# ConvFFN: eight rolling chunk slots, down projection spread over the next group's steps, convolution in two column parts

### What is the reference?

```python
D_MODEL = 1024; SEQ = 2048; DEPTH = 2; CTX_LEN = 256; D_FF = 2816

def dwconv3(x, w):
    xp = jnp.pad(x, ((0, 0), (1, 1), (0, 0)))
    return xp[:, :-2] * w[0] + xp[:, 1:-1] * w[1] + xp[:, 2:] * w[2]

def conv_ffn(h, w_up, conv_w, w_down):
    u = dwconv3(h @ w_up, conv_w)
    a, bval = u[..., :D_FF], u[..., D_FF:]
    return (jax.nn.silu(a) * bval) @ w_down

def reference(...):
    for l in range(DEPTH):
        ...
        hf = modulate(rmsnorm(lat, norm2[l]), m_lat[:, 3], m_lat[:, 4])
        lat = lat + m_lat[:, 5][:, None, :] * conv_ffn(hf, w_up[l], w_conv_ffn[l], w_down[l])
        if not last:
            ...
            hfc = modulate(rmsnorm(cx, norm2[l]), m_ctx[:, 3], m_ctx[:, 4])
            cx = cx + m_ctx[:, 5][:, None, :] * conv_ffn(hfc, w_up[l], w_conv_ffn[l], w_down[l])
    return rmsnorm(lat, final_norm)
```

### What does the change do?

`big` now holds eight chunk slots, used in rotation, in place of four chunk slots and two slots of down-projection weights; the groups are four of four chunks and two of three. The down projection of a group is cut into its (tile, output block) pieces, and these are spread over the steps of the next group; the additions are spread between the convolution instructions. Each convolution and product is done in two column parts that run across both segments (a two-column gap of zeros separates them), and Silu likewise. The weights of the down projection come chunk by chunk into six slots in `mreg`, `KTt` and `ytp`.

```diff
@@ plan of the ConvFFN @@
+F0 = [0, 258, 770, 1282, 1794]
+FEND = NT + 2
+GROUPS = [[0, 1, 2, 3], [4, 5, 6, 7], [8, 9, 10, 11], [12, 13, 14, 15], [16, 17, 18], [19, 20, 21]]
+
+
+def parts_of(l):
+    return [[0, 1, 2], [3, 4]] if l < DEPTH - 1 else [[1, 2], [3, 4]]
+
+
+def downs_of(l):
+
+
+    where = {}
+    for g in range(1, len(GROUPS)):
+        spots = [(g, jj, p) for jj in range(len(GROUPS[g])) for p in range(2)][1:]
+        todo = [(g - 1, ti, dch) for ti in full_tiles(l) for dch in range(8)]
+        for n, s in enumerate(spots):
+            where[s] = todo[n * len(todo) // len(spots):(n + 1) * len(todo) // len(spots)]
+    return where
+
+
+def split_over(items, n):
+    return [items[i * len(items) // n:(i + 1) * len(items) // n] for i in range(n)]
+
+
 BRIN = [0, 1, 2, 3, 4, 5, 6, 7, 8, 9]
 BROFF = [(0, 4), (4, 2), (6, 2), (8, 2)]
 
 
 def plan():
 
-    ring, tf, rs, tb, mh, yt = Slots(4), Slots(2), Slots(2), Slots(2), Slots(6), Slots(2)
+    ring, tf, rs, tb, mh, yt, wd = Slots(4), Slots(2), Slots(2), Slots(2), Slots(6), Slots(2), Slots(6)
 
     def norm(l, w, ti):
         for k in range(8):
...
@@ -434,10 +454,10 @@
         latT = sb("latT", [128, 8, SEQ], F32)
         cxT = sb("cxT", [128, 8, CTX], F32)
         hT = sb("hT", [128, 8, NT], BF16)
-        big = sb("big", [128, 8, NT], BF16)
-        pbuf = sb("pbuf", [128, 2, NT], BF16)
+        big = sb("big", [128, 8, FEND], BF16)
+        pbuf = sb("pbuf", [128, 2, FEND], BF16)
         KTt = sb("KTt", [128, NT], BF16)
-        Vt = sb("Vt", [128, 18, 128], BF16)
+        Vt = sb("Vt", [128, 19, 128], BF16)
         cbt = sb("cbt", [128, NCB], BF16)
         identf = sb("identf_sb", [128, 128], F32)
         smalls = sb("smalls_sb", [128, NS], F32)
...
         stage = big[:, :, :].rearrange("p a b -> p (a b)").bitcast(F32)
         bigf = big[:, :, :].rearrange("p a b -> p (a b)")
-        xcs = big[:, 0:4, :].rearrange("p a b -> p (a b)").rearrange("p (t k s c) -> p t k s c", t=18, k=2, s=2)
-        xp = big[:, 0:2, :].rearrange("p a b -> p (a b)").rearrange("p (t c) -> p t c", t=18)
-        ca = KTt[:, :]
+        xcs = bigf[:, 0:9216].rearrange("p (t k s c) -> p t k s c", t=18, k=2, s=2)
+        xp = bigf[:, 0:4608].rearrange("p (t c) -> p t c", t=18)
         cb2 = Vt[:, :, :].rearrange("p t c -> p (t c)")
         ost = stage[:, 0:8192].rearrange("p (z s d) -> p z s d", z=2, s=4)
 
-        def wslot(g):
-            return big[:, 4 + 2 * (g % 2):6 + 2 * (g % 2), :].rearrange("p a b -> p (a b)")[:, 0:GSZ * 1024]
+        mflat = mreg[:, :, :].rearrange("p a b -> p (a b)")
+
+        def wdn_at(l, j):
+            i = wdp.slot[("wdn", l, j)]
+            if i < 3:
+                return mflat[:, i * 1024:(i + 1) * 1024]
+            return KTt[:, (i - 3) * 1024:(i - 2) * 1024] if i < 5 else ytp[:, :, :].rearrange("p a b -> p (a b)")
+
+        def hid(j):
+            return big[:, j % 8, :]
+
+        def fcols(ti):
+            return slice(F0[ti], F0[ti] + CW[ti])
+
+        def ffn_end(part):
+
+            return 1280 if part == 0 else FEND
 
         def br_in(kk, ti):
             return big[:, kk, cols(ti)] if kk < 8 else pbuf[:, kk - 8, cols(ti)]
@@ -627,6 +661,15 @@
                     mm(bk[:, 0:CW[ti]], [(wo[:, dch * 128:(dch + 1) * 128], y)]).then_inc(
                         *up(acc_done, ("ob", l, c, ti, dch),
                             frees=([("yt", l, c, ti)] + ([("wout", l, c)] if last else [])) if dch == 7 else []))
+
+            def down(l, g, ti, dch):
+                js = GROUPS[g]
+                done = ti == 4 and dch == 7
+                bk = claim("dp", l, g, ti, dch)
+                for j in js:
+                    pe.wait_ge(at("wdn", l, j), at("hid", l, j, 1))
+                mm(bk[:, 0:CW[ti]], [(wdn_at(l, j)[:, dch * 128:(dch + 1) * 128], hid(j)[:, fcols(ti)]) for j in js]).then_inc(
+                    *up(acc_done, ("dp", l, g, ti, dch), frees=[x for j in js for x in (("wdn", l, j), ("hid", l, j))] if done else []))
 
             for gi in range(5):
                 st = stage[:, (gi % 2) * 4096:(gi % 2 + 1) * 4096].rearrange("p (t d) -> p t d", t=4)
@@ -778,21 +821,19 @@
 
                 for ti in full:
                     sums(l, 1, ti)
-                for g in range(NGRP):
-                    njj = min(GSZ, NFF - g * GSZ)
-                    for jj in range(njj):
-                        j = g * GSZ + jj
-                        for ti in full:
-                            proj(("ua", l, j, ti), ("wup", l, j), 0, ti)
-                            proj(("ub", l, j, ti), ("wup", l, j), 1, ti, last=(ti == full[-1]))
-                    w = wslot(g).rearrange("p (j c) -> p j c", j=GSZ)
-                    for ti in full:
-                        for dch in range(8):
-                            bk = claim("dp", l, g, ti, dch)
-                            pe.wait_ge(at("wdn", l, g), at("hid", l, g * GSZ + njj - 1))
-                            mm(bk[:, 0:CW[ti]], [(w[:, jj, dch * 128:(dch + 1) * 128], big[:, jj, cols(ti)]) for jj in range(njj)]).then_inc(
-                                *up(acc_done, ("dp", l, g, ti, dch),
-                                    frees=[("wdn", l, g)] if dch == 7 and ti == full[-1] else []))
+                where = downs_of(l)
+                for g, js in enumerate(GROUPS):
+                    for jj, j in enumerate(js):
+                        for p, tis in enumerate(parts_of(l)):
+                            late = split_over(where.get((g, jj, p), []), len(tis))
+                            for ti, downs in zip(tis, late):
+                                proj(("ua", l, j, ti), ("wup", l, j), 0, ti)
+                                proj(("ub", l, j, ti), ("wup", l, j), 1, ti, last=(ti == full[-1]))
+                                for d in downs:
+                                    down(l, *d)
+                for ti in full:
+                    for dch in range(8):
+                        down(l, len(GROUPS) - 1, ti, dch)
 
             for ti in range(1, 5):
                 sums(DEPTH, 0, ti)
@@ -918,20 +959,25 @@
 
                 for ti in full:
                     norm(l, 1, ti)
+                def silu(j, p):
+                    c = slice(F0[full[0]] if p == 0 else 1280, ffn_end(p))
+                    act.wait_ge(at("cv", l, j, 0, p))
+                    e.activation(out=hid(j)[:, c], in_=hid(j)[:, c], func=AF.Silu).then_inc(*up(silu_done, ("sl", l, j, p)))
+
                 for j in range(NFF):
-                    for ti in full:
-                        if j:
-                            act.wait_ge(at("cva", l, j - 1))
-                        evac(pbuf[:, 0, cols(ti)], bank("ua", l, j, ti)[:, 0:CW[ti]], ("ua", l, j, ti), ("uas", l, j, ti))
-                        if j:
-                            act.wait_ge(at("cvb", l, j - 1))
-                        evac(pbuf[:, 1, cols(ti)], bank("ub", l, j, ti)[:, 0:CW[ti]], ("ub", l, j, ti), ("ubs", l, j, ti))
-                    act.wait_ge(at("cva", l, j))
-                    e.activation(out=ca[:, lo:hi], in_=ca[:, lo:hi], func=AF.Silu).then_inc(*up(silu_done, ("sl", l, j)))
+                    for p, tis in enumerate(parts_of(l)):
+                        for n, ti in enumerate(tis):
+                            for half, u in enumerate(("ua", "ub")):
+                                if j:
+                                    act.wait_ge(at("cv", l, j - 1, half, 0 if ti < 2 else 1))
+                                evac(pbuf[:, half, fcols(ti)], bank(u, l, j, ti)[:, 0:CW[ti]], (u, l, j, ti), (u, l, j, ti, "sb"))
+                            if n == 0 and (p or j):
+                                silu(j if p else j - 1, 1 - p)
+                silu(NFF - 1, 1)
 
             for ti in range(1, 5):
                 norm(DEPTH, 0, ti)
-                act.wait_ge(at("dp", DEPTH - 1, NGRP - 1, 4, 7))
+                act.wait_ge(at("dp", DEPTH - 1, len(GROUPS) - 1, 4, 7))
                 if ti > 2:
                     act.wait_ge(at("out", ti - 2))
                 for k in range(8):
@@ -1099,31 +1145,64 @@
 
                 for ti in full:
                     norm(l, 1, ti)
-                for g in range(NGRP):
-                    njj = min(GSZ, NFF - g * GSZ)
-                    for jj in range(njj):
-                        j = g * GSZ + jj
-                        if j:
-                            dve.wait_ge(at("hid", l, j - 1))
-                        for ti in full:
-                            dve.wait_ge(at("uas", l, j, ti))
-                        conv3(l, ca, pbuf[:, 0, :], _off["wcf"][0] + (l * 44 + j) * 3, ("cva", l, j))
-                        for ti in full:
-                            dve.wait_ge(at("ubs", l, j, ti))
-                        conv3(l, cb2, pbuf[:, 1, :], _off["wcf"][0] + (l * 44 + 22 + j) * 3, ("cvb", l, j))
-                        dve.wait_ge(at("sl", l, j), at("cvb", l, j))
```

(119 more changed lines are left out.)

### What did one profiled run look like?

One profiled execution on the slowest core, in us unless ns is written; L12 is line 12 of the kernel. 1 busy time (PEld: TensorE's weight loads), 2 busy tenths in 40 slices (PEclk: granted clock), 3 DMA queues, 4 the chain that ended last, 5 costly groups with the idle time before them and its releaser, 6 DMA issues.

```text
span 4047.0 us, 49944 instructions; the slowest of 8 cores (4026.7 to 4047.0 us)
## 1 busy us (share of the span) xinstructions
PE 3207.5 (79%) x15381; PEld 1382.5 (34%) x15660; DVE 1968.5 (49%) x2539; ACT 1483.8 (37%) x2622; POOL 476.5 (12%) x518
## 2 busy tenths in 40 slices
PE   3379578878888887887777677899988887888885
PEld 2135222222444433443332334222233332333332
DVE  0502512111556568777777404211146667777775
ACT  2323466667211124222223314788821113222224
POOL 0000210100233220000000001000023331000000
PEclk7599889999989888998988898999989998999996
DMA  8352111210110122111110341000011112111102
GB/s 188 61 151 57 39 32 27 37 32 16 26 33 17 33 41 40 27 27 27 26 17 1 73 135 35 6 1 1 1 33 33 33 33 48 32 32 32 32 5 83
DMA packets 56700, 162.08 MB, mean 40 GB/s; under 512 B 5888, under 2 KB 6912, under 8 KB 54912
## 3 DMA queue, kind: packets, MB, share of 16 engines
q0 software_dynamic: 26784, 95.56, 13.6%
q1 hardware_dynamic: 29664, 63.31, 5.1%
HBM read 246.02 MB, written 8.39 MB: 63 GB/s over the span
## 4 chain that ended last, share of the span: by engine, by line
PE 61%; DVE 14%; DMA 11%; issue 7%; ACT 4%; POOL 2%; DVEq 0%; ACTq 0%; SPq 0%; POOLq 0%; another core or an unknown queue 0%
PE ps L566 60%; DMA ring<-wbr 3%; DMA mreg<-dftl 3%; DMA ring<-wmod 3%; DVE tf L974 2%; DVE Vt L1012 2%; DVE KTt L1012 2%; DVE Vt L1015 2%; ACT pbuf L840 2%; DMA big<-x 1%; DVE tf L1070 1%; DVE tb L986 1%; DVE latT L1081 1%; POOL tf L1156 1%; DVE KTt L1009 1%
## 5 line engine op out<-in xcount | busy, mean ns | idle before, releaser
L566 PE MATMUL ps<-hT,ring 128*128 128x512 bf16 (+1 forms) x6296 | 1424.5, 380 | 128.1 <-DMA ring<-win 61.0
L566 PEld LDWEIGHTS ps<-hT,ring 128*128 128x128 bf16 x6416 | 642.4, 101 | 830.4 <-issue 186.1
L903 ACT ACTIVATE mreg<-ps 128x512 bf16<-128x512 f32 (+1 forms) x1168 | 626.5, 592 | 199.8 <-PE ps L566 199.0
L566 PE MATMUL ps<-big 128*128 128x512 bf16 (+1 forms) x1552 | 351.0, 387 | 187.3 <-DVE big L1115 183.4
L566 PE MATMUL ps<-mreg,cbt 128*128 128x512 bf16 (+1 forms) x1168 | 453.2, 388 | 14.3 <-issue 7.0
L566 PE MATMUL ps<-mreg,Vt 128*128 128x512 bf16 (+1 forms) x1092 | 428.1, 392 | 39.9 <-ACT mreg L903 39.9
L840 ACT ACTIVATE pbuf<-ps 128x512 bf16<-128x512 f32 (+1 forms) x396 | 203.3, 589 | 636.1 <-PE ps L566 527.7
L916 ACT ACTIVATE tb<-ps 128x512 bf16<-128x512 f32 (+1 forms) x288 | 165.1, 573 | 720.3 <-PE ps L566 716.8
L1081 DVE SCALAR_TENSOR_TENSOR latT<-ps,vecs,latT 128x512 f32<-128x512 f32 x512 | 341.1, 742 | 0.0
L1124 DVE SCALAR_TENSOR_TENSOR latT<-ps,vecs,latT 128x512 f32<-128x512 f32 x384 | 282.5, 749 | 55.3 <-PE ps L566 20.6
L566 PEld LDWEIGHTS ps<-big 128*128 128x128 bf16 x1584 | 161.2, 103 | 377.9 <-issue 219.5
(11 more groups left out here) (84 smaller groups left out, 2655.2 us busy)
## 6 DMA issues: line engine op xcount, KB each, us to landing
mreg<-dftl SPq DMA_DIRECT2D x128, 256.0 KB, 2.9
ring<-wmod POOLq DMA_DIRECT2D x48, 512.0 KB, 8.2
ring<-win POOLq DMA_DIRECT2D x48, 512.0 KB, 6.6
ring<-wup POOLq DMA_DIRECT2D x44, 512.0 KB, 5.2
big<-wdn POOLq DMA_DIRECT2D x12, 1024.0 KB, 8.8
mreg<-rope SPq DMA_DIRECT2D x40, 256.0 KB, 2.6
big<-x SPq DMA_DIRECT2D x4, 2048.0 KB, 13.5
out<-big SPq DMA_DIRECT2D x4, 2048.0 KB, 6.6
```

The lines of the kernel that those rows point to most:

```text
L566: ins = e.matmul(out, a, b, start=start and i == 0, stop=stop and i == n - 1)
L903: e.activation(out=mreg[:, mhp.slot[n], 0:W], in_=bank("s", l, pi, hh)[:, 0:W], func=AF.Exp, scale=0.125).then_inc(*up(exp_done, n, frees= ...
```

### How long did it take before?

| | us |
|---|---|
| time, median of 3 runs | 4065.18 (4048.57 to 4092.61) |
| profiled execution, its own time | 4048.88 |
| its span, slowest core | 4047.0 |
| PE busy | 3207.5 (79%) |
| DVE busy | 1968.5 (49%) |
| ACT busy | 1483.8 (37%) |

### What did the forecast say?

The busier engine, TensorE, was to bound each ConvFFN group. Savings of 5 x 19 us in layer 0 and 5 x 15 in layer 1, less about 15, gave 155 us off 4,048 to 4,065: 3,895 us, range 3,845 to 3,950.

### What happened to the run time?

Run time went down by 5.6%.

The changed kernel takes 3,827.68 us (median; 4,065.18 us before). The ratio is 0.9436 with a 95% interval of 0.9398 to 0.9474: 5.6% faster. The profiled execution of after took 3,826.49 us, its span is 3,824.9 us against 4,047.0 us.

The account below looks back on a forecast made before the run.

Parts of the forecast that it names:

- A group costs the busier engine: ConvFFN, layer 0: down pass hidden beside the next group's work, leaving TensorE's 93 us against VectorE's 89 us per group.
- The 117 us of before: ConvFFN group of layer 0 before the change: 4 x 18.06 us chunks, 31 us down pass, 13.8 us until the next convolution.
- the 5% allowance: ConvFFN group: TensorE and VectorE, nearly equal, wait for each other in order, so 98 us instead of 93 us.
- The 89 us: VectorE's work per ConvFFN group in layer 0: four chunks at an estimated 16.2 us plus 24 us of additions.
- the ends: First ConvFFN group has nothing to hide and the last pass stays bare: about 15 us taken off the saving.
- The way to the other side: ConvFFN: in-order waits lock engines in step, nothing is hidden, extra convolution instructions remain: 4,110 us; slower by over 1% 0.03.

### Why the prediction had the mechanism and the direction right and the gain too small

The forecast was 3,895 us, with a range of 3,845 to 3,950 us; the kernel took 3,828 us. It forecast 155 us off the ConvFFN and the trace shows 221 us.

**The main cause.** In the ConvFFN TensorE hardly waits any more: its idle time fell from 133.7 to 18.3 us in layer 0 and from 96.1 to 20.1 us in layer 1. Its own work is an estimate of 22 chunks x 108 matmuls x 0.216 us = 513 us in layer 0 (72 matmuls of 512 columns for the up projection of a chunk, 36 for its share of the down projection; in the trace of the changed kernel one starts 0.216 us after the other), and 456 us in layer 1 with 96 matmuls a chunk. Before, the two layers took 672 and 569 us, so TensorE lost 159 and 113 us there; now they take 538 and 483 us, and 25 and 27 us are lost. Two runs that undo one part of the change each show that this takes both parts. The table has the time from one convolution to the one four chunks later, with the pass that belongs to them, as the traces show it, and the time of the kernel:

| | group, layer 0 | group, layer 1 | time |
|---|---|---|---|
| before | 117.1 us | 98.9 us | 4,049 us |
| spread down pass, convolution over all columns | 112.8 us | 88.7 us | 3,972 us |
| column parts, bare down pass | 103.6 us | 93.2 us | 3,932 us |
| the change, both | 93.4 us | 82.9 us | 3,827 us |
| TensorE's own work in a group (432 and 384 matmuls) | 93.3 us | 82.9 us | |

Without the column parts the changed kernel is 145 us slower, without the spreading 105 us. Against the kernel before, the two runs are 77 and 117 us faster, both parts together 222 us. Not all of the 77 and 117 us is due to the part that was left in: both runs kept a convolution that runs across both segments at once, by which a chunk of layer 0 without a pass took 16.53 us with the convolution whole, 18.06 us before. Over 22 chunks that is an estimate of 34 us; no run tests it alone. With the pass spread but the convolution whole, ScalarE could not empty banks while VectorE convolved, and VectorE waited 6.2 to 8.5 us in each step of layer 0 for copies. With the parts but a bare pass, TensorE still waited 8.4 us for a group's product.

**What held.** A group costs the busier engine, and that is TensorE: the forecast had 93 us of work for it in layer 0, and the group takes 93.43 us. The 117 us of before was right as a sum, in part by luck: it counts a wait of 2.6 us for copies before each of four chunks as well as the long wait behind the pass, but the fourth chunk has none and takes 15.6 us, not 18.06; and the pass takes 33.6 us to its last addition (1,747.60 to 1,781.20 us), not 31 us. The two slips cancel.

**The step that failed: the 5% allowance.** The forecast put VectorE at 89 us a group, nearly equal to TensorE, and added 5% (98 us) for waits in order. No such loss shows: the group takes 93.4 us, and TensorE is busy for 398.7 of 400 us. Nor does it show when VectorE is as busy as the forecast had it. With an extra instruction of about 0.6 us in each of a chunk's four convolution parts, 9.9 us a group, the kernel took 3,865 us; VectorE was busy for 88.9 us of a group of layer 0 and waited for TensorE for only 2.4 us in two groups, and these still took 93.43 and 93.36 us (the first group with a pass 94.7 us). In layer 1 the same extra work put VectorE's above TensorE's 82.9 us, and a group took 84.1 us: the busier engine, with nothing on top. So a group cost the busier engine even where the two were nearly equal, and the allowance was wrong by itself.

The 89 us was too much besides. A chunk's convolutions and product take 15.65 us, not the estimated 16.2 us: the parts run across both segments and so take the place of the split by segments, 14 instructions of VectorE a chunk in layer 0 where there were 13. And the additions, priced at 0.67 us from a stretch where they run one after another, cost less between two instructions of a convolution, where they fill the gap that the second of them has to wait anyway. The kernel after with an addition in between, then without one (timeline, layer 0):

```profile
1749.75 1.29 DVE L1179 SCALAR_TENSOR_TENSOR big<-pbuf,smalls_sb,big 128x1024 bf16<-128x1024 bf16 x1
1750.95 0.75 DVE L1152 SCALAR_TENSOR_TENSOR latT<-ps,vecs,latT 128x512 f32<-128x512 f32 x1
1751.61 1.28 DVE L1184 SCALAR_TENSOR_TENSOR big<-pbuf,smalls_sb,big 128x1024 bf16<-128x1024 bf16 x1
...
2043.80 1.28 DVE L1179 SCALAR_TENSOR_TENSOR big<-pbuf,smalls_sb,big 128x1024 bf16<-128x1024 bf16 x1
2045.19 1.29 DVE L1184 SCALAR_TENSOR_TENSOR big<-pbuf,smalls_sb,big 128x1024 bf16<-128x1024 bf16 x1
```

From one convolution instruction to the next it is 1.86 us with the addition and 1.39 us without: the addition costs 0.47 us. An estimate for the group is 4 x 15.65 + 36 x 0.47 = 80 us beside TensorE's 93 us; it is a lower one, as an addition that does not stand between two such instructions costs 0.66 us. By VectorE's waits for TensorE, 21 us in two groups, it is 83 us. The allowance cost the forecast 4.6 us in each of five groups of layer 0 and about 1 us in layer 1 (98.9 - 82.9 = 16.0 us saved, 15 us forecast): 28 us.

**The second mis-sized term: the ends.** The forecast took 15 us off because the first group has nothing to hide and the last pass stays bare. The ends gained instead: 221 us - 5 x (23.7 + 16.0) us leaves 22 us on the other side. The traces show where, layer 0 and layer 1: the first convolution starts 4.2 and 4.3 us sooner after the first up projection, because it needs only part of the columns (with the convolution whole it came as late as before, 23.6 us in layer 0); the four chunks of the first group are 9.6 and 0.9 us shorter, in layer 0 mostly by the convolution across both segments; and the wait for the product before the last pass fell from 17.1 to 11.9 us and from 12.5 to 11.3 us. That is some 25 us; the groups of three chunks take some of it back, as they save less than the 23.7 us of a group of four (in layer 0 an estimate of 117.1 - 18.06 - 78.2 = 20.8 us). Together the two terms are 28 + 37 = 65 us of the 66 us that were missing.

**What did not happen.** The way to the other side, engines locked in step so that nothing is hidden, with 4,110 us, is what the run with the whole-column convolution shows in part: there the group of layer 0 is 112.8 us in spite of the spreading. The column parts, whose extra instructions the forecast counted as a cost, are what prevents it.

### What carries over to other kernels?

When two changes each remove one of two waits in the same loop, look for the engine whose bare work is the floor and add up its work: here both together reached that floor (93.4 us against 93.3 us), while each alone kept a wait that the other would have covered. Work that is spread over another loop's steps only hides if the buffers of that loop can be emptied meanwhile, so count which buffer a long instruction holds, and cut that instruction. An allowance for engines that wait for each other in order needs a wait in a trace to rest on: in this kernel, with the buffers in parts and the work spread in small pieces, a group cost the busier engine even with the other one at 89 busy us of 93.4. Price the instructions of the less busy engine in the place where they will stand.

### What did the runs show of the hardware that had not been expected?

An instruction of VectorE costs less of its time when it stands between two that depend on each other: an addition of 0.75 us took 0.67 us in a row of independent ones (32 in 21.3 us) and 0.47 us between dependent convolution instructions, which follow each other with a gap of 0.11 us, while independent ones start some 0.09 us before the one ahead ends. The kernel makes a dependent instruction wait for a semaphore of the one ahead; whether the gap is that wait or the data was not taken apart. The fixed part of such an instruction, from 0.48 us for 255 columns and 2.35 us for 2,047 before, is about 0.21 us. The Trainium skill (VectorE: DVE Perf Modes, section on the TRN2 errata) says that instructions reading SBUF pay a fixed extra latency each, exposed between instructions. The trace agrees that there is a fixed part and that some of it lies between instructions; that an independent instruction hides some of it is what these rows add.

The granted clock in the ConvFFN of layer 0 rose from 0.91 to 0.98. Before, TensorE had waited 17.1 us for the product when a pass began, and the clock of the first 5 us was lower than after it (stretches of the kernel before: us, busy us of PE, PEld, DVE, ACT and POOL, then the granted clock, DMA share and GB/s):

```profile
1747.00:1752.00 5.00, 4.40 (x28) 3.38 (x29) 2.83 (x7) 0.00 (x0) 0.00 (x0) 0.65 0.00 0
1752.00:1764.00 12.00, 11.89 (x58) 5.70 (x59) 10.32 (x15) 0.00 (x0) 0.00 (x0) 1.00 0.01 2
```

That is 2.4 GHz in the second stretch and in part of the first 1.2 GHz. The Trainium skill (TensorE: Matmul & The Clock Gate, Part 1) says that an idle TensorE falls to the lower of two clocks; the trace agrees. It is a small part of the gain: an estimate is 35% of 5 us, about 1.8 us a pass, beside the 23.7 us by which a group became shorter.
